# Two-layer transformer trunk, first FFN's start: modulation summed by column halves, gate work spread over h's first half, two weight remainders on GpSimd, bias and mask loads moved back

## What was changed

- The 16 first ada tiles now hold half of the columns of both shift and scale: tiles 0 to 7 give columns 0 to 511 of both, tiles 8 to 15 columns 512 to 1023. Each half is summed, reduced on TensorE and turned into shift and gain by itself (`first_columns`, `first_shift_gain`).
- With the first half, h's input rows 0 to 511 are made, and TensorE runs GA of step 0 and GA of step 1 (its results in banks 0 and 2). Then come the columns of the second half, GB of step 0, GB of step 1, with `turn(0)` between its token halves. The first down projection writes banks 0 to 3 and so waits for the product of step 1 too. The units come in the order GA0, GA1, GB0, GB1.
- The low parts of units 1 and 2 are made on GpSimd.
- Unit 0 is loaded ahead of ada tiles 4 to 7, unit 1 ahead of 8 to 11, and unit 2 ahead of 12 to 15.
- ScalarE's write of the bias scratch, its wait for it, and the loads of bias, masks and sinks stand behind the high part of unit 3, ahead of the first silu.

```diff
@@ -46,6 +46,7 @@
 ADA_STEPS = 8
 ADA_FIRST = 2
 WIDE = 64
+HALF = D // 2
 ADA_COLS = (4 * D, 3 * D)
@@ -94,6 +95,16 @@
 def evicted(p, on_dve):
     return sum(1 for v in QKV_ORDER[:p] if (v in ON_DVE) == on_dve)
+
+
+def lo_on_pool(u):
+
+    return u in (1, 2)
+
+
+def lo_count(u, on_pool):
+
+    return sum(1 for i in range(u + 1) if lo_on_pool(i) == on_pool)
 def job_slots(step):
@@ -226,6 +237,7 @@
         ps = ctx.enter_context(nc.psum_tensor("ps", [P, 8, 512], F32))
         GU, TB, MODB = 4, 6, 7
+        FIRST_BANK = (7, 6)
         QB, MB, SB, MID, OB = 0, 2, 4, 6, 7
...
@@ -332,6 +346,8 @@
         def quarter(l, s, t, q):
+            if l == 0 and s == 0:
+                return q // 2 * 4 + t * 2 + q % 2 + 1
             return ((l * NSUB + s) * TOK + t) * 4 + q + 1
         def y_bank(l, s, t, half):
@@ -359,6 +375,17 @@
                 self.counted(ins)
                 self.eng.wait_ge(self.s, self.n)
+        def wait_lo(eng, u):
+
+            if lo_on_pool(u):
+                eng.wait_ge(lo_pool, lo_count(u, True))
+            else:
+                eng.wait_ge(lo_ready, lo_count(u, False))
+
+        def gate_bank(l, f, j, t):
+
+            return 2 * t if l == 0 and f == 0 and j == 1 else GU + t
+
         block = ctx.enter_context(nc.Block())
         def used(l, k):
@@ -383,8 +410,10 @@
             return (l * 2 + f) * KC * ADA_STEPS + (j - 1) * KC
-        def ffn_unit(q):
-
+        def ffn_unit(q, opening):
+
+            if opening and q in (1, 2):
+                return ("GA", "GB")[q - 1], 2 - q
             if q < 2:
                 return ("GA", "GB")[q], 0
             if q == FFN_UNITS - 1:
@@ -396,7 +425,7 @@
             r = w_raw[:, unit_of(l, k) % RAW, :]
             f, q = (0, k) if k < FFN_UNITS else (1, k - FFN_UNITS - MIX_UNITS)
             if 0 <= q < FFN_UNITS:
-                kind, j = ffn_unit(q)
+                kind, j = ffn_unit(q, l == 0 and f == 0)
                 if kind == "D":
                     rows = A["ffn_w_down"][l, f, j * FB:j * FB + FB, :].rearrange("(c p) n -> p c n", p=P)
                     v = r.rearrange("p (c n) -> p c n", n=D)
@@ -446,9 +475,10 @@
                 if n >= 4:
                     sp.wait_ge(ada_done, n - 3)
-                b, k = n // KC, n % KC
-                sp.dma_start(ada_raw[:, n % 4, :],
-                             A["ada_w"][0, k * P:k * P + P, b * D:b * D + D]).then_inc(ada_full[n % 4], 16)
+                h, k = n // KC, n % KC
+                sp.dma_start(ada_raw[:, n % 4, :].rearrange("p (b x) -> p b x", b=2),
+                             A["ada_w"][0, k * P:k * P + P, 0:2 * D].rearrange("p (b x) -> p b x", b=2)[:, :, h * HALF:h * HALF + HALF])\
+                    .then_inc(ada_full[n % 4], 16)
             for n in range(4):
                 first_modulation(n)
@@ -464,7 +494,7 @@
             def load(l, k):
                 u = unit_of(l, k)
                 if u >= RAW:
-                    sp.wait_ge(lo_ready, u - RAW + 1)
+                    wait_lo(sp, u - RAW)
                 for dst, src in unit_parts(l, k):
                     sp.dma_start(dst, src).then_inc(raw_full[u % RAW], 16)
@@ -476,15 +506,15 @@
                     sp.wait_ge(ada_done, 13 + k)
                 sp.dma_start(ada_raw[:, k % 4, :], A["ada_w"][0, k * P:k * P + P, 2 * D:3 * D]).then_inc(ada_gate[k % 4], 16)
+            load(0, 0)
             for n in range(4, 8):
                 first_modulation(n)
-            load(0, 0)
+            load(0, 1)
             for n in range(8, 12):
                 first_modulation(n)
-            load(0, 1)
+            load(0, 2)
             for n in range(12, 16):
                 first_modulation(n)
-            load(0, 2)
             for k in range(4):
                 first_gate(k)
@@ -561,6 +591,11 @@
             pool.memset(hid_v[:, :, :, :], 0.0).then_inc(setup_in[3], 1)
             pool.memset(cmp_p[:, :, :], 0.0).then_inc(setup_in[3], 1)
+            for u in (1, 2):
+                pool.wait_ge(hi_ready, u + 1)
+                pool.tensor_tensor(w_lo[:, u % RING, :], w_raw[:, u % RAW, :],
+                                   w_hi[:, u % RING, :].bitcast(F32), ALU.subtract).then_inc(lo_pool, 1)
+
         @block.scalar
         def _(act):
@@ -654,7 +689,7 @@
                             act.wait_ge(gu_done, n + j + 1)
                         else:
                             act.wait_ge(unit_used, used(l, k0) + end)
-                        act.activation(ffn_s[:, t, :], ps[:, GU + t, 0:FB], ACT.Silu).then_inc(silu_done, 1)
+                        act.activation(ffn_s[:, t, :], ps[:, gate_bank(l, f, j, t), 0:FB], ACT.Silu).then_inc(silu_done, 1)
                         if j == 0 and t == 0 and opened:
                             hi_parts(l, k0 + 3)
                     units(0)
@@ -665,7 +700,7 @@
                     units(2)
                 for j in range(FSTEPS - 1):
-                    step(j, max(3 * j, 1), lambda i: hi_parts(l, k0 + 3 * j + AHEAD + i))
+                    step(j, max(3 * j, 1 if opened else 2), lambda i: hi_parts(l, k0 + 3 * j + AHEAD + i))
                 def next_units(i):
                     if i == 0:
@@ -737,8 +772,6 @@
             act.wait_ge(setup_dve, 1)
             act.activation(c_act[:, :], stat[:, 8:16], ACT.Silu).then_inc(setup_in[3], 1)
-            act.wait_ge(setup_dve, 3)
-            act.dma_start(A["scratch"][:, :, :].rearrange("a h n -> h a n"), vec[0:8, :, 0:384]).then_inc(scratch_out, 16)
             act.wait_ge(x_in, 16)
             act.preload_act_table_set(SQRT)
             for t in range(TOK):
@@ -746,7 +779,19 @@
             for t in range(TOK):
                 scale_x(0, 0, t)
             hi_parts(0, 0)
+            for t in range(TOK):
+                for q in range(2):
+                    round_quarter(0, 0, t, q)
             hi_parts(0, 1)
+            hi_parts(0, 2)
+            act.wait_ge(mod_made, mods_before(0, 0))
+            for t in range(TOK):
+                for q in (2, 3):
+                    shift_quarter(0, 0, t, q)
+                    round_quarter(0, 0, t, q)
+            hi_parts(0, 3)
+            act.wait_ge(setup_dve, 3)
+            act.dma_start(A["scratch"][:, :, :].rearrange("a h n -> h a n"), vec[0:8, :, 0:384]).then_inc(scratch_out, 16)
             act.wait_ge(scratch_out, 16)
             sc = A["scratch"]
             for i in range(2):
@@ -758,11 +803,6 @@
             act.dma_start(cmp_01[:, :, :], A["k_cmp01"]).then_inc(const_in, 16)
             act.dma_start(sink[:, :, :].rearrange("p l h -> p (l h)"),
                           A["attn_sinks"].rearrange("l h -> (l h)").unsqueeze(0).to_broadcast([P, DEPTH * HEADS])).then_inc(const_in, 16)
-            act.wait_ge(mod_made, mods_before(0, 0))
-            high_h(0, 0, 0)
-            high_h(0, 0, 1)
-            hi_parts(0, 2)
-            hi_parts(0, 3)
             act.preload_act_table_set(SILU)
             for l in range(DEPTH):
                 ffn(l, 0)
...
@@ -981,7 +1021,7 @@
                     n = (l * 2 + f) * FSTEPS
                     for t in range(TOK):
                         dve.wait_ge(silu_done, n * 2 + j * 2 + t + 1)
-                        dve.tensor_tensor(ffn_a[:, t, :], ffn_s[:, t, :], ps[:, GU + t, FB:2 * FB], ALU.mult).then_inc(act_done, 1)
+                        dve.tensor_tensor(ffn_a[:, t, :], ffn_s[:, t, :], ps[:, gate_bank(l, f, j, t), FB:2 * FB], ALU.mult).then_inc(act_done, 1)
                     if j == 0 and (l > 0 or f > 0):
                         lo_parts(l, k0 + 3)
                     sums(0)
@@ -1147,8 +1187,6 @@
             dve.tensor_copy(stat[:, 8:16], ps[:, 6, 112:112 + KC]).then_inc(setup_dve, 1)
             dve.wait_ge(setup_in[1], 32)
             dve.memset(rel[32:33], 1.0).then_inc(setup_dve, 1)
-            dve.wait_ge(setup_pe, 2)
-            dve.tensor_copy(vec[0:8, :, 0:384], ps[0:8, 4:6, 0:384]).then_inc(setup_dve, 1)
             dve.wait_ge(setup_in[3], 6)
             def first_sum(n):
@@ -1163,33 +1201,46 @@
                                                    in1=acc, op0=ALU.mult, op1=ALU.add)
                 ins.then_inc(ada_done, 1)
-            for n in range(8):
+            def first_shift_gain(h, made):
+
+                cols = ps[:, FIRST_BANK[h], 256:256 + KC]
+                c0 = 4 * h
+                dve.wait_ge(setup_pe, 9 + h)
+                made.counted(dve.tensor_tensor(modc[:, 0, c0:c0 + 4], cols[:, 0:4], adab_t[:, c0:c0 + 4], ALU.add))
+                made.done(dve.tensor_tensor(modc[:, 0, KC + c0:KC + c0 + 4], cols[:, 4:8], adab_t[:, KC + c0:KC + c0 + 4], ALU.add))
+                made.done(dve.scalar_tensor_tensor(out=mod_a[:, 0, c0:c0 + 4], in0=modc[:, 0, KC + c0:KC + c0 + 4], scalar=1.0,
+                                                   in1=ln_t[:, 0, c0:c0 + 4], op0=ALU.add, op1=ALU.mult))
+
+            for n in range(4):
                 first_sum(n)
+            dve.wait_ge(setup_pe, 2)
```

(74 more changed lines are left out.)

## The program it belongs to

```python
def sandwich(x, mod, i, ln_pre, ln_post, fn, res_w):
    shift, scale, gate = mod[:, i, 0][:, None, :], mod[:, i, 1][:, None, :], mod[:, i, 2][:, None, :]
    h = rms_norm(x, ln_pre[i]) * (1 + scale) + shift
    return x + res_w * gate * rms_norm(fn(h), ln_post[i])
...
    c_act = jax.nn.silu(c)
    for l in range(DEPTH):          # 2 layers; x (1, 256, 1024), D_FF 2816
        mod = (c_act @ ada_w[l] + ada_b[l]).reshape(bsz, N_SUB, 3, D_MODEL)
        x = sandwich(x, mod, 0, ln_pre[l], ln_post[l],
                     lambda h: swiglu(h, ffn_w_gate[l, 0], ffn_w_up[l, 0], ffn_w_down[l, 0]), FFN_RES)
        x = sandwich(x, mod, 1, ...token_mixing..., 1.0)
        x = sandwich(x, mod, 2, ...swiglu with ffn_w_*[l, 1]..., FFN_RES)
```

## Baseline

| what | value |
|---|---|
| median of 3 runs | 1439.09 us (1438.53 to 1440.38) |
| the profiled execution | 1436.26 us, its span 1434.5 us |
| TensorE (PE) busy | 1362.8 us, 95% |
| VectorE (DVE) / ScalarE (ACT) / GpSimd (POOL) busy | 1002.8 / 696.1 / 1.2 us |
| PE busy, 0 to 48 us / 48 to 60 / 60 to 80 / 80 to 100 | 13.93 / 11.84 / 19.46 / 20.00 us |
| granted TensorE clock in those stretches, share of full | 0.87 / 0.83 / 1.00 / 1.00 |
| DMA share in those stretches | 0.97 / 0.73 / 1.02 / 0.92 |

### One profiled run, no edit

The page is one execution under the profiler, slowest core; times in us unless marked ns, Lnnn a source line. Parts: engine busy times, 40 slices in busy tenths (PEclk is TensorE's granted clock), DMA queues, the critical chain, the costliest instruction groups (busy, mean ns, idle before and its releaser), DMA issues.

```text
span 1434.5 us, 18690 instructions
## 1 busy us (share of the span) xinstructions
PE 1362.8 (95%) x7413; PEld 1145.1 (80%) x7413; DVE 1002.8 (70%) x1459; ACT 696.1 (49%) x997; POOL 1.2 (0%) x9
## 2 busy tenths in 40 slices
PE   2799999999999999999999999999999999999998
PEld 2688888989777787888888888899887778788886
DVE  5777886586887757677766787666788876654543
ACT  2534435554666447343465434374455654644442
POOL 0000000000000000000000000000000000000000
PEclk9799999999999999999999999999999999999999
DMA  9998984744455553888828899647335555275550
GB/s 335 332 325 295 312 303 146 211 121 145 148 190 192 177 176 123 288 286 272 275 77 284 305 318 309 220 120 210 132 107 174 195 186 177 85 239 194 187 176 30
DMA packets 207815, 300.30 MB, mean 209 GB/s; under 512 B 11847, under 2 KB 153935, under 8 KB 205680
## 3 DMA queue, kind: packets, MB, share of 16 engines
q1 hardware_dynamic: 204760, 296.49, 62.1%
q10 hardware_dynamic: 2968, 2.62, 0.6%
HBM read 298.00 MB, written 1.07 MB: 208 GB/s over the span
## 4 chain that ended last, share of the span: by engine, by line
PE 66%; DVE 15%; ACT 10%; issue 5%; DMA 3%; SPq 2%; DVEq 0%; ACTq 0%
PE ps L1359 20%; PE ps L1361 20%; PE ps L1360 20%; DVE w_lo L862 4%; ACT w_hi L576 4%; PE ps L1372 1%; DMA arena<-in_ada_w 1%; PE ps L1434 1%; ACT arena L694 1%; DVE arena L1338 1%; DMA w_raw<-in_w_in 1%; SPq L533 1%; PE ps L1753 1%; PE ps L1399 1%; DVE x L946 1%
## 5 line engine op out<-in xcount | busy, mean ns | idle before, releaser
L862 DVE TENSOR_TENSOR w_lo<-w_raw,w_hi 128x2048 fp32r<-128x2048 f32 x204 | 466.5, 2289 | 178.7 <-ACT w_hi L576 177.5
L576 ACT ACTIVATE w_hi<-w_raw 128x2048 fp32r<-128x2048 f32 x204 | 389.5, 1910 | 195.6 <-PE ps L1361 156.7
L1359 PE MATMUL ps<-w_hi,h_hi 128*128 128x512 f32 (+2 forms) x1056 | 407.0, 385 | 6.7 <-DVE h_lo L914 6.1
L1361 PE MATMUL ps<-w_hi,h_lo 128*128 128x512 f32 (+2 forms) x1056 | 399.7, 379 | 0.0
L1360 PE MATMUL ps<-w_lo,h_hi 128*128 128x512 f32 (+2 forms) x1056 | 399.3, 378 | 0.0
L1359 PEld LDWEIGHTS ps<-w_hi,h_hi 128*128 128x128 f32 x1056 | 200.0, 189 | 44.7 <-issue 6.3
L1361 PEld LDWEIGHTS ps<-w_hi,h_lo 128*128 128x128 f32 x1056 | 199.9, 189 | 37.7
L1360 PEld LDWEIGHTS ps<-w_lo,h_hi 128*128 128x128 f32 x1056 | 200.3, 190 | 34.5
L1359 PE MATMUL ps<-w_hi,act_hi 128*128 128x512 f32 x480 | 191.6, 399 | 9.1 <-DVE arena L1118 9.1
L1360 PE MATMUL ps<-w_lo,act_hi 128*128 128x512 f32 x480 | 190.0, 396 | 0.0
L1361 PE MATMUL ps<-w_hi,act_lo 128*128 128x512 f32 x480 | 189.9, 396 | 0.0
(11 more groups left out here) (201 smaller groups left out, 1309.9 us busy)
## 6 DMA issues: line engine op xcount, KB each, us to landing
w_raw<-in_w_in SPq DMA_DIRECT2D x104, 512.0 KB, 4.7
arena<-in_ada_w SPq DMA_DIRECT2D x48, 1024.0 KB, 7.3
w_raw<-in_ffn_w_gate SPq DMA_DIRECT2D x88, 512.0 KB, 4.0
w_raw<-in_ffn_w_up SPq DMA_DIRECT2D x88, 512.0 KB, 5.1
w_raw<-in_ffn_w_down SPq DMA_DIRECT2D x88, 512.0 KB, 4.6
arena<-in_ada_w SPq DMA_DIRECT2D x24, 512.0 KB, 6.6
w_raw<-in_w_branch SPq DMA_DIRECT2D x24, 512.0 KB, 4.7
arena<-in_ada_w SPq DMA_DIRECT2D x16, 768.0 KB, 6.6
```

The costliest lines, as they stand in the source:

```text
L576: act.activation(w_hi[:, u % RING, :], w_raw[:, u % RAW, :], ACT.Copy).then_inc(hi_ready, 1)
L862: dve.tensor_tensor(w_lo[:, u % RING, :], w_raw[:, u % RAW, :], w_hi[:, u % RING, :].bitcast(F32), ALU.subtract).then_inc(lo_ready, 1)
L1359: pe.matmul(out_, lh, rh, start=first, stop=False, skip_group_check=True)
L1361: return pe.matmul(out_, ll, rh, start=False, stop=last, skip_group_check=True)
```

## A guess before measuring

TensorE, practically always busy from 60 us, was taken to set the pace: 15 us won at the start turn idle, the first down projection starts 8 to 9 us later, nothing gives them back, so 1447.5 us, range 1440.5 to 1454.

## On the chip

Run time went up by 1.4%.

The changed kernel takes 1459.63 us (median, 1458.21 to 1462.37), the kernel before beside it 1439.74 us: ratio 1.0141, 95% interval 1.0125 to 1.0157. It is 1.4%, some 20 us, slower. The profiled execution took 1462.37 us, its span is 1460.6 us. That is 26.1 us above the span of the profiled execution before (1434.5), more than the 19.9 us between the medians: the one before was quick for its kernel (1436.26 us against 1439.74) and this one slow for its own.

The account below looks back on a forecast made before the run.

Parts of the forecast that it names:

- the front is won and turns into idle time: TensorE's start: first product near 33 us, some 15 us sooner, all of it turning into idle TensorE time.
- eight sums of 1.28 us behind h's first half end at about 46 us: VectorE: makes h's first half, then eight second-half sums of 1.28 us each, to about 46 us.
- the DMA block of ScalarE's queue lies on the path and costs about 10 us: ScalarE's queue ahead of the first silu: 8 us of DMA work, some 2 us for the awaited scratch write.
- shift, gain and the rest of ScalarE's work would end at about 57 us: Shift and gain at about 50.5 us, then ScalarE's four h quarters and unit 3's high part until about 57 us.
- the down projection follows silu by 13 to 14 us: VectorE's fixed order: three low parts, four gate sums and act_lo, 13 to 14 us, precede the product of step 1.
- The sum: Silu at about 68 us, first down projection at about 82 us, 8 to 9 us later than before; time 1447.5 us.
- The way in which it might have been faster: Cheap DMA issues, earlier halves: silu before 59 us, down projection near 71 us, time 1436 us; chance of faster 0.13.

## Afterwards

### Why the prediction was wrong

The direction was right, the size was not: 1447.5 us in a range to 1454 was forecast, 8 us slower; 1459.6 us was measured, 20 us slower.

The main cause of the measured outcome: the first silu comes 18.1 us later than before (77.92 for 59.83 us), and with it the first down projection, 91.68 for 73.17 us, up to which TensorE's order needs gate products of steps 0 and 1. In the 127 us behind that point TensorE has no idle time in either kernel, so those 18.5 us stay, and 2.4 us come on top, as TensorE starts again at half clock. Two things hold silu back, and each was taken out alone. With ScalarE's scratch write and its eight loads moved into an earlier wait the kernel took 1450.9 us and the down projection came 9.1 us sooner. With GpSimd's two subtractions put on VectorE it took 1453.2 us and the down projection came 6.5 us sooner. With both, and the loads spread so that they hardly press on the tiles, it took 1444.8 us, and the down projection came 15.75 us sooner. What is left there is 2.8 us of later down projection and 3.0 us of restart at half clock, 5.8 us by the trace, against 5.0 us between the medians of that kernel and of the kernel before beside it.

These sums meet the medians only to within some us. The profiled executions of the changed kernel and of the kernel before differ by 26.1 us, 18.5 up to the first down projection and 7.6 behind it. The restart is 2.4 of the 7.6; the other 5.2 us lie further on, most of them in TensorE's busy time, and no run here shows that the change made them. Seven executions of the kernel before lie nearly as far apart (1436.6 to 1441.2 us).

Point by point:

- That the front is won and turns into idle time: right. The first product came at 34.2 us (33 forecast, 48.2 before), and TensorE then stood 6.5, 7.0 and 7.3 us at three places.
- That eight sums of 1.28 us behind h's first half end at about 46 us: wrong, and this is the step that failed. They ended at 55.5 us. The forecast gave GpSimd's work no price for VectorE. Two of the sums began while GpSimd was subtracting and took 5.42 and 5.45 us, 8.3 us more than two of 1.28; each ended 1.1 us behind the end of GpSimd's instruction. A sum that waits so counts as busy, not as idle. With the subtractions on VectorE every sum was back at 1.28 to 1.37 us and the sixteenth ended at 50.1 us; that kernel's 1453.2 us lie inside the forecast range, the changed kernel's 1459.6 do not. The Trainium skill, "SBUF — State Buffer", section "Who interferes with whom", has this rule: a VectorE instruction with two inputs in SBUF contends with a GpSimd instruction that reads SBUF, and the later one is blocked for the whole of the other. The trace agrees: both sums read two SBUF operands and lasted until GpSimd's subtraction had ended, and the sum that started first, at 37.58 us, took 1.28 us. The turns went the other way too: GpSimd's subtractions began at 38.22 and 43.26 us, while a sum was still under way, until 38.86 and 44.39 us.
- That the DMA block of ScalarE's queue lies on the path and costs about 10 us, 8 of issuing and 2 of waiting: right. ScalarE stood 10.4 us for it, and silu came 10.3 us sooner with the block moved. The parts were not as forecast: issuing took 7.8 us, the wait for the 24 KB scratch write 4.66 us and not 2, but 2.1 us of that wait ran beside a high part. The same block in the kernel before, put ahead of its silu, took 7.1 us with two high parts running under it, and that kernel was 0.31% (0.16 to 0.46) slower.
- That shift, gain and the rest of ScalarE's work would end at about 57 us: 66.2 us was measured, 9.2 us late, by the sums. That is nearly all of the 9.9 us by which silu missed its forecast (77.9 for 68 us).
- That the down projection follows silu by 13 to 14 us, through VectorE's order of low parts, gate sums and act_lo: right, 91.68 - 77.92 = 13.76 us. That this order binds is shown by moving the gate sums out of it, in the kernel with both holds taken out: down came 3.0 us sooner. The time did not fall (1448.6 for 1447.3 us), since gate tiles and units share one load queue, which then stood still until the sums came.
- The sum: with silu at 77.9 instead of 68 us, 9.9 us are added to the 8.4 us forecast, and the restart at half clock, which was not in the sum, adds 2.4: 20.7 us, for 19.9 measured.
- The way in which it might have been faster, cheap DMA issues and silu before 59 us, did not come about in any form of the changed kernel: the earliest silu, with both holds out, was at 62.2 us.

### What to carry to other kernels

A start made sooner is worth only what arrives at the last wait before the engine that sets the pace runs full: here 14 us won at the first product became 18.5 us lost at the first down projection. Follow the whole order to there, and put every move (DMA issues, waits, sums) on that line with its place. Work given to GpSimd is not free while VectorE reads two operands from SBUF: two subtractions of some 5 us cost VectorE's sums 8.3 us here, so count their time as VectorE's unless the two are kept apart in time. A block of DMA issues, a wait for a write to DRAM above all, belongs where its engine waits anyway, and even there its bytes can compete with the loads that end that wait: with GpSimd's work gone and the block in ScalarE's wait, three sums waited 4.1 us for their tiles, and 1.0 us with the loads spread over later steps.

### What the runs showed of the hardware beyond what was expected

- GpSimd's two subtractions of 128x2048 took 5.08 and 5.60 us, and both began while a VectorE sum was under way. From the end of that sum they took 4.4 and 4.5 us, which is an estimate of what one takes by itself; VectorE takes 2.29 us for the same. That is 1.9 times; the Trainium skill, "GPSIMD Engine Reference", section "Engine selection", gives about 2 times for two-input operations, and the trace agrees.
- The load of the 64 KB neg_tri, issued behind the 2 MB of bias, held ScalarE's queue for 4.00 us in the changed kernel, 1.76 before and 1.37 to 5.50 us in five kernels of the experiments; the loads behind it took 0.5 to 1.1 us as a rule, twice more than 2 us. What sets these times no run here shows.
- A wait on the 24 KB write to DRAM was 1.7 us in the four kernels in which it fell in a quiet time (DMA share 0.09 to 0.14), 3.78 us at a share of 0.88, and 4.66 us at 0.97.
